# GELU taken straight from PSUM for u and v, in place of a copy and a GELU in SBUF, with new instruction orders

### What does this kernel compute?

```python
h = rmsnorm(x, norm_g[l])
proj = jnp.einsum('bsd,de->bse', h, w_in[l])
q, k, v, z_a, u_b, v_b, z_b, g_a, g_b = jnp.split(proj, pts, axis=-1)
y_a = stick_breaking_attention(q, k, v) * jax.nn.silu(z_a)      # 8 heads of 64
y_b = spatial_gating(gelu(u_b), gelu(v_b), ...) * jax.nn.silu(z_b)  # 8 groups of 64
#   spatial_gating: layer norm of gelu(v) over each group of 64,
#   mixed by a masked 128x128 matrix per group and chunk, times gelu(u)
p_a = y_a @ w_up_a[l];  p_b = y_b @ w_up_b[l]
merged = jax.nn.sigmoid(g_a) * p_a + jax.nn.sigmoid(g_b) * p_b
x = x + merged @ w_out[l]
return rmsnorm(x, final_norm_g)
```

### What was edited?

The instruction of ScalarE that empties a bank of u or v applies GELU as it reads the bank, and the stream `g` and its semaphore are gone. Whatever waited for the GELU now waits for the bank to be emptied. All four order strings are replaced: ACT_ORDER has no `g` left, and the three others are other interleavings of the same streams, in the first half (A_ORDER) as well.

```diff
 PE_ORDER = unpacked(
-    "15fafaf2afafa3fa2f2af2a3f2a3f2a11fa23f2afa5fa2f2a5fafa3fa2fafa2faoa2fafaf2afao2a2f2a2f2a2fafafaoa5f2"
...
+    "16f2a5f2afa3faf4a2faf2a10fa3fa3fa19fafa4fa3fafa2fa2fafa6fafa2fafofa2f2af3af2afa2f2aoaf2a2fafaoa4fafa"
...
 ACT_ORDER = unpacked(
...
-    "eaeaer3eae2ae2aear3aeae4ar4aeae3a2earaeaeaeae2aer2ae2a2e3aeae8ae4aea2e5a3e2ae4aeae2aeae4ae2aea2gerer"
-    "e2g2arae3aear4ae2a3e4g2e2ae4ae3ae6a2e2a2eae2ae4a2e2ae2ae3ae3ae10ar6araraegreg2ae2ar2e2aeragege4ge2ar"
...
+    "ere2re9a3e2a2ea2e2ae4ae9ae2ae2a2e2aeae4a2e3aeaea2e10ar3ar3ar4ae2r2e2a3e2aer2er2aerae2ae2a2e7a2e8a2e5"
+    "ae2ae3ae2ae3a2e2ae2ae2ae3ae7ar4ar5are2re2a2ere2a3eaea2reae4a3e6ae2ae8aeaea2e3aeae2aeaea2e6a2e9ar6ar2"
...
@@ act_empties
                 filled(e, *x)
-                e.activation(out=xbuf(j), in_=bank(*x), func=AF.Copy).then_inc(a_f, 1)
+                e.activation(out=xbuf(j), in_=bank(*x), func=AF.Gelu_apprx_tanh).then_inc(a_f, 1)
                 yield 1
@@
-    def act_gelu(e):
-        for t in range(NT):
-            for j in range(8):
-                emptied(e, "v" if j < 4 else "u", t, j % 4)
-                e.activation(out=xbuf(j), in_=xbuf(j), func=AF.Gelu_apprx_tanh).then_inc(a_ge, 1)
-                yield 1
-
     def act_lsq(e, t, b):
-        e.wait_ge(a_ge, 8 * t + b + 1)
+        emptied(e, "v", t, b)
@@
     def act_main(e):
-        follow(ACT_ORDER, e=act_empties(e), r=act_rest(e), a=act_attention(e), g=act_gelu(e))
+        follow(ACT_ORDER, e=act_empties(e), r=act_rest(e), a=act_attention(e))
@@
     def dve_gs(e, t, fc):
-        e.wait_ge(a_ge, 8 * t + fc + 5)
+        emptied(e, "u", t, fc)
@@
     def ln_s1(e, t, b):
-        e.wait_ge(a_ge, 8 * t + b + 1)
+        emptied(e, "v", t, b)
```

More of the change, by code:

```diff
@@ L33 @@
 PE_ORDER = unpacked(
-    "15fafaf2afafa3fa2f2af2a3f2a3f2a11fa23f2afa5fa2f2a5fafa3fa2fafa2faoa2fafaf2afao2a2f2a2f2a2fafafaoa5f2"
[L35 to L47, removed]
-ACT_ORDER = unpacked(
-    "2re3rer2e3ae2a2erear3ae2a3e2ae2aearer3er2ea2era2e2aere2ae4ae5ae4ae5ar2aear2ae2ae3ae4ae2a2e2a2ere4aer"
-    "2ae3ae3aer4aeae2aeae4ae2ara2eaear2aeae2ar2a2e2ae2ar2ae7a2e4a3er2a2e3aeae2are2arae2ae3ae3aear4ae2aer2"
-    "eaeaer3eae2ae2aear3aeae4ar4aeae3a2earaeaeaeae2aer2ae2a2e3aeae8ae4aea2e5a3e2ae4aeae2aeae4ae2aea2gerer"
-    "e2g2arae3aear4ae2a3e4g2e2ae4ae3ae6a2e2a2eae2ae4a2e2ae2ae3ae3ae10ar6araraegreg2ae2ar2e2aeragege4ge2ar"
[L53 to L58, removed]
@@ L59 @@
-DVE_ORDER = unpacked(
[L60 to L73, removed]
@@ L74 @@
-SP_ORDER = unpacked(
[L75 to L78, removed]
+    "16f2a5f2afa3faf4a2faf2a10fa3fa3fa19fafa4fa3fafa2fa2fafa6fafa2fafofa2f2af3af2afa2f2aoaf2a2fafaoa4fafa"
@@ new lines @@
+    "2fo2a2f2a4f2a4f2a3f2a3f2a3f2a2o2a3f2a9fafa4fa2fa4f2a2o2afo2a2f2a2faof2a3fa2f2a3f2a2fa2f2a2o2a2f2a4fa"
+    "5fafa4fa3fa2f2a4fa3f2a2o2a2f2a2f2a3f2ao2fa4f2a2o2a4f2a3f2a2f2a8fa2fa4fa6fo4fa2f2a4fao2f2a2o2a4f2a2f2"
+    "a2f2a2f2a3fa2o5fa3fa2f2a6f2ao2f2a2f2a4f2a3f2af2o2a3f2a2o5f2a3f2a2f2a2f2a2fafaf2a2f2a2o2a2f2a7fafa2f2"
+    "a3fafa2faoafao2a4f2a9faoao3afofo2a2f2a8fa2f2a2f2af2af2a3fao2ao2afao2a6fao6f2a5f2a3f2a2o2a8f2a2f2a7f2"
+    "a2f2afao2a2f2a2fa6fafa2o2a3f2a2f2a7f2a5f2o2a5f2a5fafo2a2f2a3f3af2of2a3f2aofa2f2aoafa3fa2f2a3f2aof2af"
@@ new lines @@
+    "a2f2a2f2a2fa6f2a2f2oa4f2a2f2a4f2a3f2a2oa2f2a2fa3f2a3o2a2f2a3f2a2f2a2fa10f2a8f2ao5f2a2fa2f2a3f2a2o2af"
+    "afaf2aof2afoafa2fao2a4f2a8fa3fa2f2a4fa2o2a6f2a5fo2a2f2a2fa2f2a2o2a2f2a3f2a3f2a2f2a7f2a3f2ao6fa2o2f2a"
+    "6fa4f2a6f2a3f2aoafaoaf2afa2fao2aof2afa4f2a3f2aof2a2f2a4f2a2o2a5f2a3f2a3f2a2o2a2f2a2f2aof2a2f2a2f2a6f"
+    "2afafao6f2a2o2a3f2a3f2a2f2afoa4f2a13fa2o2a2f2a2fao2a2f2a2f2a2fa2f3a2fofa2f2ao2afo2afa2fa2f2a2o2a4f2a"
+    "2f2a3f2a2o2a8f2a2fa2f2a2fa6fa2fa3fo2a2faof2a6f2a2o2a3f2a2f2a2f2aoa2f2a13f2a2f2a2o5faf2a2f2a3fa3f2afa"
@@ new lines @@
+    "2fo2aofafao2ao2aoafaf2a3f2a9f2a3f2a2o2a2f2a6fa2f2afa3fa8fafaf2afo4f2a2foa2f2a2o2a3f2a2f2a2f2a2o2a2fa"
+    "8f2ao3fa3fa6f2aofa2f2a3f2a2f2a2fa3faf3a2o2afo2a3f2a3f2a4f2a2o2a3f2a4f2a2o2a2fa4f2afo2a2f2a2fa2f2a2f2"
+    "a7f2a2f2ao4f2a2fo2a4fa4f2a3o2a12f2a10f2a2f2a4f2aoafaoaf2afa2f2aofa6fa2fa6fo3f2o7f5o34f")
+ACT_ORDER = unpacked(
+    "5rer3eaea2er3aer3a2e3a2eaeaera2eaerereaea2eaera2eare3ae2ae2ae3ae9ar2ae2arae3ae3ae4ae2aeaea2er2ae2ae2"
+    "aer4ae2aear3aeae4a3er3ae2ae2are2ae3aeae2ar2ae3ae3ae3ar2aeae2a2eara2e2a2ear2ae4ae2aeare4ae2aear5ae2a2"
+    "ere2a4er2e4aeaer4ae2arae7aeaeaear2e2aeaea2e2ae2arae3aeae4ae7ae2aeae3ae4ae2aeaeae3ae2ae2aeae5a2e2aer2"
+    "ere2re9a3e2a2ea2e2ae4ae9ae2ae2a2e2aeae4a2e3aeaea2e10ar3ar3ar4ae2r2e2a3e2aer2er2aerae2ae2a2e7a2e8a2e5"
+    "ae2ae3ae2ae3a2e2ae2ae2ae3ae7ar4ar5are2re2a2ere2a3eaea2reae4a3e6ae2ae8aeaea2e3aeae2aeaea2e6a2e9ar6ar2"
+    "are2re3a3e2aer2ea2e2reae2ae3ae3ae2ae11ae2ae3a2e4aeae2ae2ae8ae2ae2ae2ae6ar2ar6ar3ae2r2ea3er2e2ar2are3"
+    "a2e2ae2ae2ae5a2e10ae2ae4ae2ae2ae2a2e2ae4a2e3a2e5ar5ar7ar2aerer2ere2a2erere3ae2ae2a2eae4a2e14a3eae4ae"
+    "2ae2aeae2aeae2a2e8ar2ar8ar3aer2er2e2a2ereaea2re2ae2aeae2a2e2ae11ae2ae2ae4ae2ae2ae3a2e6aeae4a2e6ar4ar"
+    "ar3ar3era2e2rer2ea2e3aeaeae2ae6a2e5a3e2a9e4r")
@@ new lines @@
+DVE_ORDER = unpacked(
+    "6re3rerer2e2re3rp2ererp4ep3ep2ep2rp2e2pe4rpep3ere6r3e3p2epxperpe2pyxex2pxr2peprey2rpypxex2ep2e2rpe2p"
+    "exey3p2epre3pr2eperxperxyxpxpeprpyr2pe3p2erepx2erp2epy2prepepe3pererepyxrxpx2pex3er3prx2ere2rpeypep2"
+    "ere2p3e4prxp2rpepxereprepyeprexexe3perpexe2prerex2e2pypr3pxr2prx4ep2epxpepepryprepexpxe3pey2p3expx8p"
+    "ex2p3epe2p3expe2pxpyxr4prprp4r2pxrxrp6r3pr2xe2rerprpryre2p3rpe2rprpepxp2epe4r2expr3pe2py2erxex4pr2e2"
+    "perxepxe2per2prpep2eprxer2e2per2pe2prpe2rpexr2p2eryprprprx2p2x5r2pe2rx2pep3rp10repe2rp4ryrp2x3e3rerp"
+    "e2pxepe3perpr2pepxpeprpepx2exrxexe2pryp2erexepe2r2pexe4prpeprpepe3prpre3pr2erypr2p4rp2rp2rxp2xrp2re4"
+    "re6rxre3rerxr2p2rxepr3e3r2p2epr4pe2pe2pr2p2e3pyr2xepepx2er2x3peperpr3pxpep2eprere3perperpe2pe3prerer"
+    "exy2x2rx2rp2rp2r2prx2rpe3re3rprx3rp4rep3rep3rpepreprpeprer3p2epypxrexpe4prxpepxepe2pex4pr2prpepx2p2e"
+    "pe2pr3pery3e2rx2px2experep2rxrexexrp2e6p2rp4rprp2rp2rpx3prprp3rprepryprep2rprp2rer2pe5rxrxex2ere3re2"
+    "x2p2epepxpxpr2pepr2pepepry3pe3p2er3pepe2prprx3exe2rx2p2exe2p2rexr2er3pxperpepr2px2rp2rp2rpr2prprp4re"
+    "6rprpeprp2rpre2rpe3ryrp5x2er2e3rp3erpex2perx2pe4p2er5pepepypr3pr2pepe2pereprexeprx2ex2pexreprxpr2erp"
+    "x4p2er2prpxr4p4rx3rpr2prpre2reprp5ryrprp2re2rpep4rprpepr2er3xe2re2pexprxe2pe2pr3p2e3x3pe2perpye2pe6p"
+    "rpe2pe3p2r3ererxexpexr2eprxr2er2xerepr2prp2rpx2p7rxp2rp2rpererprp2rprp3rpe2rprpep2rprpr2pepyepe2pe8x"
+    "2ry2r2er3erer2er3erer2er2er2erer3e4r2e2r")
@@ L79 @@
+SP_ORDER = unpacked(
+    "28f2qd4fd4fq5fqyqf3d2fyfqfzy3fz2fd3fd2fqd2f2dz2fdfdfdfydfd4fq2fdfyzy2fz3fdy2d3fq10fdqz2f3d3fy2fz3fy4"
+    "fyfdfdf2d4fdfqdfdfyfz4fd3fqdz2fdfzdfd2fqfdq6fyz2fd2fdf2dfdfqzd2fy4f2d2fdfqd2fq2fdfdy2fzdfyfdfdyfq3dz"
+    "5fy5dfz2dfy2f2dz2fz2f3dq3fqfq7fdf2d2fdyfzfyf2dfdf2d2fdzfdf2d2fq3dz5fyfdfzdf3d2fdydfdfqfqdy2fzdf2dy2f"
+    "2d6f4d2fydzfdfd3fd2q2fdfdf2dfdfy2d2fd2fdzfdfdfdqfdfdfzy2d4f2d4f2df4dfzfy4fd2f2dfqyfzf2dfdfd4fydfz2d2"
+    "fd4fdfdy3fdf2d6f")
 BY_VECTOR = ()
@@ L226, in build_nc @@
     d_hT, d_ya, d_xr, d_out = sem("d_hT"), sem("d_ya"), sems("d_xr", 3), sems("d_out", 3)
-    d_wv, a_g, v_z, v_za, a_ge, a_sz, v_gs, a_lsq, v_ln, g_vr = (
-        sem("d_wv"), sem("a_g"), sem("v_z"), sem("v_za"), sem("a_ge"), sem("a_sz"), sem("v_gs"), sem("a_lsq"), sem("v_ln"),
+    d_wv, a_g, v_z, v_za, a_sz, v_gs, a_lsq, v_ln, g_vr = (
+        sem("d_wv"), sem("a_g"), sem("v_z"), sem("v_za"), sem("a_sz"), sem("v_gs"), sem("a_lsq"), sem("v_ln"),
         sem("g_vr"))
```

### What does the profiler show before the change?

How to read it: one execution, slowest core, us unless ns; L and a number is a source line. 1 busy time by engine, 2 the same in 40 slices (tenths; PEclk the granted TensorE clock), 3 DMA queues, 4 the chain that set the end, 5 groups by cost and what they waited for, 6 DMA issues and landing times.

```text
span 1386.6 us, 26337 instructions; the slowest of 8 cores (1374.7 to 1386.6 us)
## 1 busy us (share of the span) xinstructions
PE 1306.2 (94%) x7447; PEld 552.0 (40%) x7447; DVE 1118.4 (81%) x1522; ACT 1083.9 (78%) x1340; POOL 144.5 (10%) x153
## 2 busy tenths in 40 slices
PE   3798989999999999999999999998998999899996
PEld 2343434444443444344444434343443444344342
DVE  3347687858878879887999899989789899988975
ACT  2649978878889878986987997898779678776831
POOL 3100101010000101200110110020021002001201
PEclk9999999999999999999999999999999999999998
DMA  9847786889644346535545533554464345436652
GB/s 212 162 115 179 126 182 127 169 170 193 150 141 147 132 145 227 176 115 193 187 145 184 211 129 125 191 180 160 155 212 159 120 177 176 141 133 228 202 186 106
DMA packets 104891, 227.76 MB, mean 164 GB/s; under 512 B 25904, under 2 KB 70960, under 8 KB 97584
## 3 DMA queue, kind: packets, MB, share of 16 engines
q1 hardware_dynamic: 88080, 193.57, 44.2%
q0 software_dynamic: 16672, 32.51, 12.2%
HBM read 201.01 MB, written 52.30 MB: 183 GB/s over the span
## 4 chain that ended last, share of the span: by engine, by line
PE 75%; ACT 8%; issue 6%; DVE 5%; DMA 4%; POOL 0%; DVEq 0%; ACTq 0%; SPq 0%; POOLq 0%
PE ps L731 14%; PE lp L797 11%; PE ps L684 11%; PE ps L832 9%; PE ps L754 8%; PE ps L764 6%; PE ps L724 5%; PE ps L718 4%; ACT ring L1005 3%; PE ps L687 3%; DMA U<-x 2%; PE lp L813 2%; PE lp L803 2%; DVE ring L1342 1%; PE ps L667 1%
## 5 line engine op out<-in xcount | busy, mean ns | idle before, releaser
L1005 ACT ACTIVATE ring<-lp 128x1024 f16<-128x1024 f32 x576 | 565.3, 1027 | 105.3 <-PE lp L797 73.2
L1334 DVE TENSOR_TENSOR ring<-ring 128x1024 f16<-128x1024 f16 x516 | 352.3, 686 | 37.3 <-DVE ring L1334 25.6
L1342 DVE TENSOR_TENSOR ring<-ring,X 128x4096 f16<-128x4096 f16 x144 | 326.6, 2283 | 17.3 <-ACT X L1021 17.2
L731 PE MATMUL ps<-U 128*128 128x512 bf16 x1024 | 241.1, 380 | 0.4 <-ACT U L908 0.4
L797 PE MATMUL lp<-q,kT 64*128 64x512 bf16 x1152 | 215.4, 411 | 26.0 <-ACT ring L1005 22.0
L684 PE MATMUL ps<-U 128*128 128x512 bf16 x768 | 183.4, 386 | 2.7 <-DVE U L1182 2.3
L832 PE MATMUL ps<-ring,dvr 128*64 128x512 f16 x1152 | 145.8, 385 | 6.8 <-DVE ring L1342 5.7
L731 PEld LDWEIGHTS ps<-U 128*128 128x128 bf16 x1024 | 93.1, 98 | 127.2 <-issue 26.9
L797 PEld LDWEIGHTS lp<-q,kT 64*128 64x128 bf16 x1152 | 74.2, 138 | 170.6 <-issue 165.9
L754 PE MATMUL ps<-U 128*128 128x512 bf16 x512 | 123.0, 380 | 0.7 <-DVE U L1238 0.5
L764 PE MATMUL ps<-U 128*128 128x512 bf16 x512 | 118.9, 380 | 0.0
(11 more groups left out here) (87 smaller groups left out, 1351.1 us busy)
## 6 DMA issues: line engine op xcount, KB each, us to landing
U<-w_s SPq DMA_DIRECT2D x64, 768.0 KB, 5.1
U<-w_s SPq DMA_DIRECT2D x42, 1024.0 KB, 6.2
U<-x SPq DMA_DIRECT2D x60, 512.0 KB, 6.8
dvr<-dv_s SPq DMA_DIRECT2D x144, 128.0 KB, 5.3
out<-U POOLq DMA_DIRECT2D x32, 512.0 KB, 3.4
hT_s<-U SPq DMA_DIRECT2D x8, 1024.0 KB, 8.7
U<-hT_s SPq DMA_DIRECT2D x8, 1024.0 KB, 8.3
w_s<-wr POOLq DMA_DIRECT2D x16, 384.0 KB, 8.0
```

Source lines behind the costliest of these rows:

```text
L731: ins = e.matmul(ps, lhsT=w[:, o + c * 128:o + (c + 1) * 128], rhs=hT3[:, c, :], start=(c == 0), stop=(c == 7))
L1005: e.activation(out=ring[:, slot(k), :], in_=ZP[TICK["z", k] % 2], func=AF.Sigmoid, scale=-0.125).then_inc(a_sig, 1)
L1334: e.tensor_tensor(out=ring[:, slot(k), :], in0=ring[:, slot(k - 1), :], in1=ring[:, slot(k), :], op=ALU.mult).then_inc(v_pr, 1)
L1342: e.tensor_tensor(out=ring[:, k:k + 4, :], in0=ring[:, k:k + 4, :], in1=Xb[s % NX].unsqueeze(1).to_broadcast([128, 4, 1024]), op=ALU.mult) ...
```

### How fast was the old version?

| | |
|---|---|
| time, median of 3 runs | 1389.16 us (1386.91 to 1390.84) |
| time of the profiled execution | 1388.15 us |
| span of the profile, slowest of 8 cores | 1386.6 us (cores 1374.7 to 1386.6) |
| TensorE (PE) matmuls busy | 1306.2 us, 94% |
| VectorE (DVE) busy | 1118.4 us, 81% |
| ScalarE (ACT) busy | 1083.9 us, 78% |
| GpSimd (POOL) busy | 144.5 us, 10% |
| chain that ended last | PE 75%, ACT 8%, issue 6%, DVE 5%, DMA 4% |

### Faster or slower?

Run time went up by 1.1%.

The kernel with the change takes 1403.55 us (median of 4 runs, 1397.41 to 1407.76), against 1388.57 us before: ratio 1.0106, 95% interval 1.0084 to 1.0129. It is slower, by 15 us. I had forecast 1385 us with a range of 1375 to 1395.

A forecast was written before the change was run, and what follows sets the result against it. The prediction took TensorE to bound the kernel where the change acts. It summed 1389.2 - 5 + 1 to about 1385 us, for waits saved and banks held longer, with a range of 1375 to 1395 us.

The forecast's parts named there:

- TensorE bounds it; the change touches no matmul: Second half of the work: TensorE's matmuls busy 94 to 97 of 100 us, ScalarE 82 to 90, VectorE 91 to 92.
- ScalarE gets 15 to 25 us shorter: ScalarE: 64 GELU passes, 37.5 us together, go; added table switches take part back, leaving it about 15 to 25 us shorter.
- the 12 to 23 us that were forecast: ScalarE's added table loads: nine more switches to GELU, most of them also back, cost 12 to 23 us.
- A third to a half of TensorE's waits for ScalarE go away: From 400 to 1300 us TensorE waited 12.8 us for ScalarE's sigmoids and logarithms; saving this share gives 4 to 6 us.
- The 1 or 2 us that the prediction gave back: A table load ahead of a bank's GELU holds the bank 1.3 us longer, which may cost 1 or 2 us.
- The strongest way to the other side: the switches stand in the way, 1399 us: Some 20 switches at 0.5 us delay attention sigmoids and bank release, no waits saved; chance of slower by over 0.3%: 0.22.
- the other orders are redrawn from the start on, which can move either way by a few us: The other orders, redrawn from the kernel's start on, may move the time either way by a few us.

### Why was the prediction wrong?

The prediction said that TensorE bounds the kernel where the change acts, that ScalarE gets 15 to 25 us shorter, that 4 to 6 us of this reach the end, and that 1 or 2 are given back. It came out at 1385 us, against 1403.55 us measured.

**The main cause of the measured loss is the redrawn order of the first half, where no GELU runs.** With the new orders in the first half alone, and the copies, the GELUs and the orders of before behind them, the kernel was slower by 0.60% (0.35 to 0.85), over half of the 1.06%. The new order waits more for DMA, most of all for the stores of dv, which ScalarE puts into one of two buffers on their way to HBM. In the profiled executions, when the second half begins, the slowest core is 19.3 us later than before (439.4 against 420.1 us) and the median core 10 us; from there to the last tile both kernels need the same (861.4 and 860.4 us, medians). On that slowest core ScalarE stood still for stores of dv for 19.2 us, against 7.1 us on the slowest before. A third buffer for dv took the kernel after from 1.06% to 0.31% over before; in the kernel before it gained 0.31%. So the stores are about 0.44 of the 1.06%, and with three buffers in both kernels 0.6% remain (1390.35 against 1381.45 us). Part of the rest may be the loads of x, for which ScalarE also waits longer (a mean of 2.1 us on each core before, 5.2 us after); no run shows their share.

**Why the stores are late.** GpSimd converts weights with DMAs in the background, and in four stretches of late stores its queue took 32 to 69% of the DMA engines' time. With these DMAs moved away from the stores, the stores landed in 2.0 to 2.3 us (medians of the cores) in place of 4.2 to 5.3, and no wait for them was left. The time still rose to 1.9% over before, and ScalarE now waited for the loads of x, for 31.7 us on the slowest core against 9.2 us. So the shortage is one of DMA engines at certain moments, and the fix of one victim can make another. The stores were late with the old order too (medians of 3.9 to 4.6 us); with the new order ScalarE waits for them hardly more often (26 times on the 8 cores, against 23) but for twice as long in all (76 against 38 us).

**"TensorE bounds it; the change touches no matmul"** was right: its busy time went from 1306.2 to 1309.2 us. But an engine that is busy for 94% of the time has little room in which a late sigmoid could hide. In the first half TensorE waited 27.8 us for ScalarE on the slowest core, against 14.9 us on the slowest before.

**"ScalarE gets 15 to 25 us shorter"** was right as a sum of durations, and too much as busy time. GELU from PSUM takes 595 ns, as the copy did (597 ns), and the separate pass of 37.5 us is gone. The loads of GELU's table rose from 13 to 20, by seven and not nine; all table loads together rose from 84 to 101, which is 17 times 1.28, 22 us, inside the 12 to 23 us that were forecast. Added up by groups, ScalarE's instructions got 17.6 us shorter (1142.5 to 1124.9 us). Its busy time, in which overlapping instructions count once, fell by only 8.8 us (1083.9 to 1075.1 us).

**"A third to a half of TensorE's waits for ScalarE go away"**, the 4 to 6 us of gain in the sum, failed too. From 425 to 1300 us TensorE waits 15.6 us for ScalarE's sigmoids and logarithms, against 11.9 us before in the same window. Fewer passes did not bring them earlier; which work stood in front of them was not traced. The second half with its fused GELUs needs 1 us more up to the last tile and 1.8 us more behind it (104.8 against 103.0 us), so by these milestones it is a loss of about 3 us. The 1 or 2 us that the prediction gave back, for a table load that holds a bank, do not show where TensorE waits for a bank of v or u to be emptied: 0.5 us in that window, against 0.7 us before.

**"The strongest way to the other side: the switches stand in the way, 1399 us"** named a real mechanism in the wrong place. With the GELU fused and all four orders left as they were, but for the entries of the separate GELUs, it cost 2.9%, 40 us: from 425 to 1300 us TensorE then waited 23.9 us for sigmoids, against 9.2 us before. The redrawn second half avoids nearly all of that. The time it named was close by luck, since the loss came mostly from the first half.

**The step that failed** is "the other orders are redrawn from the start on, which can move either way by a few us". It is a loss of about 8 us by the kernel that has only the first half's new orders (0.60%), and of 10 us on the median core and 19 us on the slowest in the profiled execution of the kernel after. It was put at zero in the sum, without a row of the first half behind it. The trace of the kernel before had hints: DMA was 73 to 79% busy in the windows up to 400 us and 41 to 55% busy behind them, and the store of dv has two buffers only.

**What stays open.** The order of the first half alone gives 0.60%, and the second half by the milestones about 0.2%; together that is 0.8 of 1.06%, within the intervals. The two kernels that joined the old first half with the new second were 0.63% and 0.37% slower, which is more than 0.2%. The gap where they change from one order to the other was 5.7 and 4.3 us longer than in either order, but their second half began only 4.0 and 1.6 us later than before, so what the seam costs, and with it the exact price of the new second half, is not shown. Nor is it shown why the new order of the first half meets more of the traffic. The orders of single engines were not tried apart.

### What carries over to other kernels?

A change that comes with a redrawn order is two changes: read the rows of every stretch that the order covers, and look for waits with little slack behind DMA, such as a store with two buffers. Look at the spread of the cores too: here it grew from 6 to 14 us to 19 to 30 us with the same work on each core, and the waits for DMA that differ from core to core were a part of it. Before an activation function is moved into the instruction that empties a bank, see which table stands before and behind it: in this kernel a copy went anywhere without a table load, and a GELU in the same places cost 40 us.

### What did the runs show of the hardware?

A store of 128 KB landed in 2.0 to 2.3 us (medians of the cores) with the weight conversions moved away from it. With the conversions beside it the medians were 4.2 to 5.3 us, and the slowest store took 19.5 us.

A switch of ScalarE's table costs 1.28 us in these traces and little more: the load at 571.52 us begins where the GELUs before it end (571.50), and the sigmoid begins 0.02 us behind its end (572.82). The Trainium skill (ScalarE: Activation LUTs, section "What ACT_TABLE_LOAD costs") has 1283 ns for the load, and the trace agrees. It adds a drain of 1380 ns, for 2.66 us in all. Here that drain does not show, and the measurement decides.
